# Where group A's value projection is computed in a two-layer hybrid encoder kernel

### Which function is being tuned?

```python
h = rmsnorm(x, mix_norm[l])                       # (2048, 1024) a core
proj = h @ w_in[l]                                # A: 768 columns, B: 672, C: 768
a_part, b_part, c_part = jnp.split(proj, [768, 1440], axis=-1)
qa, ka, va = [t.reshape(B, S, 4, 64) for t in jnp.split(a_part, 3, axis=-1)]
out_a = dilated_attention(qa, ka, va, pos, slopes_a)   # windows, dilations 1, 4, 16
out_b = mla_attention(q_b, k_b, v_b)                   # 8 heads, full 2048 x 2048 softmax
out_c = diff_attention(q_c, k_c, v_c, pos, slopes_c, lam)
x = x + concat(out_a, out_b, out_c) @ w_out[l]
```

### Which lines change?

The eight pieces of A's values leave the list that is dealt over B's steps; the other products are dealt over the same steps by the same rule, now more thinly. A new helper, `values`, is the loop that made C's values; it is called for A's values at the start of `project_ac` as well, with four whole slots of four token tiles each. ScalarE evicts them with two copies a slot, where VectorE had evicted eight half slots. The DMAs to `vR` and A's attention wait for the new evictions.

```diff
 A_PIECES = ([("aq", r, n) for r in range(2) for n in range(4)] + [("ak", r, n) for r in range(2) for n in range(4)] +
-            [("av", 0, n) for n in range(8)])
+            [])
 # sp_program
-        for n in range(8):
-            w.wait_ge(*made(l, "av", 0, n))
+        w.wait_ge(*freed(("av", l, 3)))
         w.wait_ge("pv", T.at("pv", ("b", l, 255)))
 # pe_program, a_piece
-        if kind == "av":
-            for j in range(2):
-                x, c = divmod(2 * a + j, 8)
-                ins = e.matmul(o[:, x * 256:(x + 1) * 256], t.hT[:, c, (2 * n + x) * 128:(2 * n + x + 1) * 128],
-                               t.wA[1][:, c, 128:384], start=(x == 0 and c == 0), stop=(x == 1 and c == 7))
-            return ins
 # pe_program
     def project_ac(l):
         m = 3 * l + 1
         R.i = 0
+        values("av", l, t.wA[1])
         wv = piece(l, 6, 384)
...
             proj(("pj", l, "ck", 1, th), m, wv, 0, th)
+        values("cv", l, wv)
+
+    def values(kind, l, wv):
+
         for k4 in range(4):
-            key = ("cv", l, k4)
+            key = (kind, l, k4)
             s = slot(key)
...
     def group_a(l):
         w.wait_ge("vma", T.at("vma", l))
-        for n in range(8):
-            evicted(l, "av", 0, n)
+        for r in range(2):
+            for n in range(4):
+                evicted(l, "ak", r, n)
+        for k4 in range(4):
+            freed(("av", l, k4))
 # act_program
     def project_ac(l):
+        w.wait_ge("vma", T.at("vma", l))
+        for k4 in range(4):
+            key = ("av", l, k4)
+            s, sem, v = full(key)
+            w.wait_ge(sem, v)
+            src = t.SL[s].rearrange("p (k r h e) -> p k r h e", k=4, r=2, h=2)
+            for hv in range(2):
+                ins = e.copy(t.vA[:, k4 * 4:(k4 + 1) * 4, :, hv * 128:hv * 128 + 64], src[:, :, :, hv, :])
+            ins.then_inc(*T.free(s, key))
 # dve_program, evict
-        elif kind == "av":
-            if n == 0:
-                w.wait_ge("vma", T.at("vma", l))
-            src = o.rearrange("p (k r h e) -> p k r h e", k=2, r=2, h=2)
-            for hv in range(2):
-                ins = e.tensor_copy(t.vA[:, 2 * n:2 * n + 2, :, hv * 128:hv * 128 + 64], src[:, :, :, hv, :])
-            ins.then_inc(*done)
```

### What does the profiler show before the change?

The page is one execution under the profiler, slowest core; times in us unless marked ns, Lnnn a source line. Parts: engine busy times, 40 slices in busy tenths (PEclk is TensorE's granted clock), DMA queues, the critical chain, the costliest instruction groups (busy, mean ns, idle before and its releaser), DMA issues.

```text
span 3437.0 us, 60622 instructions; the slowest of 8 cores (3425.5 to 3437.0 us)
## 1 busy us (share of the span) xinstructions
PE 3307.1 (96%) x24302; PEld 1642.9 (48%) x24624; DVE 1178.7 (34%) x1602; ACT 1559.9 (45%) x1712; POOL 266.7 (8%) x330
## 2 busy tenths in 40 slices
PE   5999999999999999999999999999998999999998
PEld 3444444656445444444444444456663444444444
DVE  3452537432342262121341212643216223512114
ACT  5110125999589941101121011489958997210112
POOL 0000012000100000001000001100001010000010
PEclk7999999999999999999999999999999999999999
DMA  6344546001342302343514324520122431042342
GB/s 145 53 72 51 79 48 114 2 2 24 69 122 63 57 1 27 37 48 39 54 15 49 34 39 51 103 23 2 20 42 73 115 69 18 13 51 24 45 52 99
DMA packets 289073, 175.69 MB, mean 51 GB/s; under 512 B 158432, under 2 KB 271584, under 8 KB 285408
## 3 DMA queue, kind: packets, MB, share of 16 engines
q0 software_dynamic: 238048, 108.15, 24.9%
q1 hardware_dynamic: 50752, 63.64, 6.1%
HBM read 223.47 MB, written 30.47 MB: 74 GB/s over the span
## 4 chain that ended last, share of the span: by engine, by line
PE 81%; ACT 10%; DVE 3%; issue 3%; DMA 1%; SPq 0%; ACTq 0%; another core or an unknown queue 0%; DVEq 0%; POOL 0%; POOLq 0%
PE ps L801 35%; PE ps L818 17%; ACT arena L1402 7%; PE ps L1149 7%; PE ps L838 3%; PE ps L1007 3%; PE ps L1200 3%; PE ps L1164 3%; PE ps L1221 2%; PE ps L1027 2%; DVE arena L1596 1%; PE ps L1054 1%; ACT arena L1443 1%; PE ps L1112 1%; DMA arena<-i_dist 1%
## 5 line engine op out<-in xcount | busy, mean ns | idle before, releaser
L801 PE MATMUL ps<-arena 128*128 128x512 bf16 x5517 | 1221.3, 381 | 18.4 <-DVE arena L1596 12.4
L801 PEld LDWEIGHTS ps<-arena 128*128 128x128 bf16 x5632 | 550.7, 98 | 686.8 <-issue 27.6
L1331 ACT ACTIVATE arena<-ps 128x1024 f32<-128x1024 f32 x176 | 180.1, 1023 | 1334.9 <-PE ps L801 1334.9
L818 PE MATMUL ps<-arena 128*128 128x512 bf16 x2760 | 607.3, 379 | 3.0
L1402 ACT ACTIVATE arena<-ps 128x1024 bf16<-128x1024 f32 x512 | 499.7, 1021 | 25.2 <-PE ps L1007 8.4
L1666 DVE TENSOR_TENSOR arena<-arena,ps 128x1024 bf16<-128x1024 f32 x176 | 214.6, 1221 | 840.4 <-PE ps L801 840.3
L1443 ACT ACTIVATE arena<-ps 128x1024 bf16<-128x1024 f32 x528 | 490.2, 1085 | 26.0 <-PE ps L1095 13.0
L818 PEld LDWEIGHTS ps<-arena 128*128 128x128 bf16 x2816 | 275.5, 98 | 330.9
L1149 PE MATMUL ps<-arena 128*128 128x512 f16 x1024 | 310.0, 385 | 6.6 <-DVE arena L1878 2.7
L1007 PE MATMUL ps<-arena 128*128 128x512 bf16 x971 | 292.5, 378 | 18.0 <-ACT arena L1402 8.7
L1680 DVE SCALAR_TENSOR_TENSOR arena<-ps,arena 128x1024 f32<-128x1024 f32 x128 | 156.7, 1224 | 369.9 <-PE ps L818 369.6
(11 more groups left out here) (157 smaller groups left out, 2297.7 us busy)
## 6 DMA issues: line engine op xcount, KB each, us to landing
arena<-ffn_w_gate POOLq DMA_DIRECT2D x44, 512.0 KB, 8.7
arena<-ffn_w_up POOLq DMA_DIRECT2D x44, 512.0 KB, 11.4
arena<-i_dist POOLq DMA_DIRECT2D x34, 512.0 KB, 5.1
arena<-ffn_w_down POOLq DMA_DIRECT2D x32, 384.0 KB, 7.1
i_x<-arena SPq DMA_DIRECT2D x12, 1024.0 KB, 14.0
arena<-i_x SPq DMA_DIRECT2D x12, 1024.0 KB, 16.2
arena<-ffn_w_down POOLq DMA_DIRECT2D x32, 320.0 KB, 13.4
i_dist<-arena SPq DMA_DIRECT2D x68, 128.0 KB, 1.8
```

The costliest lines, as they stand in the source:

```text
L801: ins = e.matmul(t.SL[s][:, n * 512:(n + 1) * 512], t.wgu[b][:, g_, c, j * 128:(j + 1) * 128], t.hT[:, c, tq * 512:(tq + 1) * 512], start= ...
L818: ins = e.matmul(t.SL[s][:, n * 512:(n + 1) * 512], wd[:, fcl, :], t.aT[:, fcl, th * 1024 + n * 512:th * 1024 + (n + 1) * 512], start=(fcl ...
L1331: e.activation(t.sg[k % 2], t.SL[s], AF.Silu).then_inc(*T.free(s, key))
```

### How fast was the old version?

| | |
|---|---|
| time, median of 3 runs | 3438.97 us (3438.27 to 3441.89) |
| profiled execution: time / span of its slowest core | 3438.59 us / 3437.0 us |
| spans of the 8 cores | 3425.5 to 3437.0 us |
| PE / PEld / DVE / ACT / POOL busy | 3307.1 / 1642.9 / 1178.7 / 1559.9 / 266.7 us |
| chain that ended last, by engine | PE 81%, ACT 10%, DVE 3%, issue 3% |
| chain, line of B's exponential (L1402) | 7% of the span |
| mean granted TensorE clock, by core | 0.985 to 0.988 |

### Did it help?

Run time stayed within half a per cent, up by 0.28%.

The changed kernel is slower: the ratio to the kernel before is 1.0028, with a 95% interval of 1.0019 to 1.0037, or about 9.6 us more (6.5 to 12.7) on 3438.97 us: a small difference, but clear of the noise. The median is 3449.13 us of 9 runs, against 3441.89 us of 9 for the kernel before beside it. Some executions of every kernel here run slow on one or both halves of the chip at a lower granted clock; they raise the medians, no ratio counts them, and the last three kernels of the experiments have one other execution each. The forecast had been 3465 us with a lower end of 3458.

A forecast was written before the change was run, and what follows sets the result against it. The prediction took ScalarE to bound group B and PE the stage ahead of group C's projections. Two layers add 28 us, about 1 us a layer returns: net 26 us, 3439 + 26 = 3465 us, range 3458 to 3473.

The forecast's parts named there:

- the direction: Whole kernel: slower than before the change, net 26 us, with chance 0.93.
- the cost of 14 us a layer: Ahead of group C's projections: 128 added matmuls of 256 columns, set by PE alone, add 13.99 us a layer.
- the evictions stay hidden: Ahead of group C's projections: two strided copies, 1.2 to 1.5 us, stay hidden beside 3.5 us of matmuls.
- Group A's stage starts later: Group A, which needs the copies of A's values between buffers, starts later by the same 14 us.
- the term given back: Group B's stage: removing dealt products returns 1 us a layer of idle ScalarE, at most 5 us.
- a floor of 257 us: Group B's stage: 256 exponentials at 1.00 us each on ScalarE keep it at about 257 us.
- a ceiling: Group B's stage: ScalarE idles 10.3 us, 4.1 us ending on attention lines; at most 5 us a layer returns.
- the rival: Group B is really paced by PE; the freed 14 us a layer return in full, about 3439 us; chance 0.04.
- The range's upper part: Group B: allows for a lower granted clock where PE now has gaps; upper end 3473 us.

The follow-up runs named there:

- the last three kernels of the experiments: The changed kernel with products dealt at even steps, exponentials over 960 of 1024 columns, or A's values from four of eight chunks: 3471.01, 3440.25, 3441.39 us.
- run 83: No run number: 83 counts steps. That run is the changed kernel with A's keys from one and queries from two of eight chunks, ratio 0.9992.

### Why was the prediction right on one side and wrong on the other?

**What decided the time.** The change adds 14.0 us of matmuls a layer in a stage that only TensorE sets, and gets back 8.6 us a layer in group B's stage (262.5 to 253.9 us). Net 5.4 us a layer, 10.8 us for two layers; measured, a ratio of 1.0028, about 9.6 us slower. The forecast was 26 us slower. The 8.6 us come from fewer crowded steps: products "dealt" over the 256 steps of group B's attention are free as the first of their step, and the second or third costs about 0.13 us. Before the change 109 products a layer were second or third, after it 45.

**Right: the direction, and the cost of 14 us a layer.** The prediction priced the moved matmuls by group C's values, which have the same shape: 13.99 us for 128 matmuls. The stage between B and A went from 43.7 to 57.7 us on every core and in both layers. With half of the moved matmuls left out it was 50.7 us, 7.0 us less, so it is TensorE's time in full. This is 109 ns for each matmul of 256 columns, with a granted clock of 1.00. The Trainium skill, TensorE: Matmul & The Clock Gate, section Back-to-back issue gap, gives N / 2.4 + 2.5 ns for a warm isolated gap, 109 ns at 256 columns; by that formula the trace agrees, although these matmuls, each with its weight load, follow one another without a break.

**Right: the evictions stay hidden.** The prediction put two strided copies at 1.2 to 1.5 us a slot. They took 1.07 us, and ScalarE waited 2.42 us for TensorE between them. Group A's stage starts later by the added matmuls, as forecast, and its own length shows no clear shift (77.0 and 77.7 us).

**Wrong: the term given back, 1 us a layer forecast and 8.6 us measured.** The failed step is the reading that 48 exponentials in 48.15 us, a start every 1.00 us, are ScalarE's own pace, and that 256 of them keep a floor of 257 us. It seemed sound, since the timeline joined them in one row with no idle time. Three things were wrong in it:

- An exponential of 1021 ns does not need a microsecond to itself. When its scores are there early, it starts 0.92 us after the one before and overlaps it by a tenth of a microsecond. A start every 1.00 us was a mixture of intervals of 0.92, 0.99 and 1.11 us, and the timeline prints no gap as short as the one in the last. The Trainium skill, ScalarE: Activation LUTs, section What ACT_TABLE_LOAD costs, says that back-to-back ACTIVATEs overlap by about 93 ns; the trace agrees with about 0.10 us.
- The long intervals are those of steps in which TensorE had two dealt products. TensorE's work of a step takes 0.89 us with one product and 1.10 us with two. Over all cores and both layers of the kernel before, the next exponential started 0.95 us after the one before it where the step had one product, 1.12 us where it had two and 1.33 us where it had three. The change made 64 products fewer second or third, and at 0.13 us each they are the 8.6 us.
- The floor was lower than 257 us, and it was not ScalarE's alone. With most of the keys' and queries' products cut from the changed kernel, group B took 247.9 us; the changed kernel, at 253.9 us, was still 6 us above that. In that run 83 steps a layer have no dealt product and 166 have one, and both kinds take 0.96 to 0.97 us. This is half a turn of one of the two PSUM slots for scores: an exponential of 1.02 us, 0.14 us until the next scores start, 0.59 us of scores, 0.15 us until their exponential starts, 1.91 us for two steps. With each exponential 0.05 us shorter, the steps with one product in the changed kernel shrank by 0.025 us, half of it, as the turn asks.

**The idle time was taken as a ceiling.** The prediction held that at most 5 us a layer could come back, because ScalarE's listed idle time in 250 us was 10.3 us and only 4.1 us of it ended on attention matmuls. But the stage shrank by 8.6 us while listed idle time fell by 6.0 us a layer. The remainder was overlap regained, which no idle column shows. TensorE's idle time of 6.5 us ahead of the scores, from which the prediction priced the rival, came from a trace that lacks records; on a core with all 492 score matmuls it was 1.3 us.

**The rival was half right.** It said that TensorE paces group B and all 14 us come back. TensorE paced only the steps with two products or more. When A's values were cut to an eighth in the kernel before, 56 products fewer, B shrank by 7.3 us and not by the 12 us of TensorE's own time for them. When the number of products was kept in the changed kernel and they were merely dealt at even steps, two or three at a time, B grew by 5.1 us. That is a third of what 0.13 us for each of the 112 more crowded products would make, since the empty steps between them win time back (0.93 us each instead of 0.96 to 0.98).

**What stays open.** Whether a third slot for scores would lift the floor of 248 us was not tried, nor was what sets the 0.14 and 0.15 us of the two hand-overs. The price of a crowded product is an average and no constant: 0.13 us in the change, 0.16 us where the keys were cut, 0.05 us with empty steps between. The range's upper part, kept for a lower granted clock in group B, was not needed: on core 0 the clock in the changed kernel's group B was 0.97 in the first 50 us of the stage in layer 0 and 1.00 in the four stretches behind it.

### What carries over to other kernels?

Before calling an engine saturated, take the spacing of its starts, not its busy share or a merged row, and compare it with the closest spacing that the same instruction reaches anywhere in the trace; if it alternates between several values, count which steps are the slow ones. Where filler work is dealt over the steps of a loop, its price rises in steps: here the first piece fits into the loop's slack and is free, and the second in the same step sticks out. So moving work out pays for the pieces that stuck out, and moving it into a stage bound by that engine costs all of it. And where two engines hand a few buffers back and forth, add up one turn of a buffer before naming either as the limit.

### What did the hardware show that was not expected?

ScalarE's back-to-back exponentials of 128x1024 are 1021 ns long but start 0.92 us apart when their input is early. One that waits for its scores starts 0.15 us after their end even while the one before still runs, so that the overlap falls from 0.10 to 0.03 us (a spacing of 0.99 us) and no idle time appears. TensorE's busy share says little here: on core 1, whose trace has all score matmuls, it was 49.5 to 49.9 us in the four stretches of 50 us from 640 to 840 us before the change and 49.2 to 49.6 us after it, though a fifth of the dealt products was gone. The Trainium skill, Perfetto Trace Analysis, section Identifying the Most-Contended Engine, says that matmul busy time is not a good measure of how close a kernel is to roofline, because pipelined matmuls look smaller in the trace than they are; these rows show another side of it, a share that hardly moves when work is taken away.
